# Splitting the first expert's weights inside the output stage of a one-core encoder layer

## The chip, the cores and the metric

The kernel runs on one core of a Trainium2 chip. The metric is the device time of one execution in microseconds (us), lower is better.

## What is computed

One layer of a streaming encoder, for a prompt of 1024 rows and a sample of 32 rows, all in fp32 with a model width of 1024. A conditioned RMSNorm, one input projection, two recurrent mixers, an output projection with gated residual, a second conditioned RMSNorm, a router that picks two of 16 experts for every row (first one of four groups, then two experts in it), the experts, and a last RMSNorm. The part that matters here:

```
h  = rmsnorm(x) * (1 + scale2) + shift2                # 1056 rows
for e in range(16):
    hid = silu(h @ W_gate[e]) * (h @ W_up[e])          # 1024 -> 512
    y  += combine[:, e] * (hid @ W_down[e])            # 512 -> 1024
x  = x + gate2 * y
```

## The kernel before

**fp32 as two parts.** TensorE multiplies in a faster reduced-mantissa fp32 format. To keep the precision, each operand is split: ScalarE copies the raw value into a tile of that format (the high part), VectorE subtracts the high part from the raw value (the low part), and each product is three matmuls (high x high, high x low, low x high). One expert has 6 MB of weights in twelve chunks of 128 x 1024 values. Two chunks make a pair, so there are six pairs: 0 and 1 are read by the first half of the gate/up product, 2 and 3 by the second half, 4 and 5 by the down product. The helper `split(x, p)` splits pair `p` of expert `x`; its ScalarE form writes `w_hi` and signals `hi_done`, its VectorE form waits for `hi_done`, writes `w_lo` and signals `lo_done`.

**The stages.** `phase_output` does the output projection for nine tiles of rows, tile by tile, and the routing in four groups of tiles. For each routing group VectorE computes places in a list in memory (`entry`), and GpSimd writes the row numbers there by two indirect DMAs a tile (L1453, "scatter" below); GpSimd ends the stage by waiting until all are in memory. SyncE (SP) loads the first expert's weights during this stage: chunks 0 to 5 in tiles 4 and 5 of the loop, chunks 6 to 11 after the last projection matmul. All engines meet at the end of the stage.

`phase_experts` then starts with this chain: SP loads the lists (L1852), GpSimd copies a column of them into `index` (L1883), GpSimd gathers 128 rows of h by an indirect DMA (L1887), TensorE transposes them (L2127), ScalarE makes `x_hi` (L1945), VectorE makes `x_lo` (L2064), and TensorE begins the products of expert 0 (L2226). Beside this chain ScalarE and VectorE split the six pairs of expert 0, in their own program order: ScalarE pairs 0 to 2, `x_high`, pairs 3 to 5; VectorE pairs 0 and 1, `x_low`, pair 2, pairs 3 to 5.

**The order of the loads.** The raw weights of all experts go through the same twelve buffers. SP loads pair `p` of expert `x` when `lo_done` says that pair `p` of expert `x - 1` was split, and when a second semaphore, `rest_pe`, says that TensorE has finished the "rest" tile of the expert before. (A rest tile holds the rows beyond 128 of an expert, 32 at a time, and is multiplied with the raw weights themselves, L2149 and L2167.) Expert 0 has no rest tile here. Each `load_chunk` issues two DMAs, so a pair takes four.

```
with sp.Fori(1, NE) as x:
    before = plan(sp, sp.snap(x + 64), 2 * NTOK // REST)
    for c in range(CH):
        if c % 2 == 0:
            ...
            sp.wait_ge(lo_done, split)
            carry(sp, idle)
            sp.wait_ge(rest_pe, turned)
            carry(sp, idle)
        load_chunk(sp, s, sp.snap(x * 1), c, raw[c], raw_in[c // 2])
```

Of the kernel before, what the change touches and what calls it, by code (L numbers as in the profile page):

```python
# [27 lines left out]
P = 128  # L28
D = 1024
# [1269 lines left out]
def phase_output(nc, s):  # L1299
# [5 lines left out]
    with ExitStack() as ctx:  # L1305
        sb, ps, sem = allocate(nc, ctx, "output")
        raw = s.raw
        w_rest = sb("w_hi", [P, KD - (CHUNKS - RAW), D], F32R)
# [31 lines left out]
        cleared, list_clear = sem("cleared"), sem("list_clear")  # L1340
# [37 lines left out]
        def _(sp):  # L1378
# [39 lines left out]
            for i in range(NT):  # L1418
                w = rows_of(i)
                if 0 < i < NT - 2:  # L1420
                    o_tile(i + 2)
                if 0 < i < NT - 1:
                    x_tile(i + 1)
                sp.wait_ge(h2_done, i + 1 if i < NT - 1 else NT + 1)
                at = ORDER[i] * P
                sp.dma_start(s.h_scr[at:at + w, :], h2[0:w, i % 2, :]).then_inc(h_stored, 16)
                if i == 4:

                    sp.wait_ge(lo_done, KD)
                    for c in range(3):  # L1430
                        load_chunk(sp, s, 0, c, raw[:, c], prefetched)
                if i == 5:

                    for c in range(3, RAW):
                        load_chunk(sp, s, 0, c, raw[:, c], prefetched)
                    sp.dma_start(s.x_scr, x_dec[:, :]).then_inc(prefetched, 16)
            sp.wait_ge(mm_done, 2 * NT)
            for c in range(RAW, CHUNKS):
                load_chunk(sp, s, 0, c, s.more[:, c - RAW], prefetched)
            sp.wait_ge(h_stored, 16 * NT)  # L1440
            sp.wait_ge(prefetched, 32 * CHUNKS + 16)
# [16 lines left out]
        def _(act):  # L1458
# [15 lines left out]

            def exponentials(group):

                lo, hi = GROUPS[group]
                act.wait_ge(less_max, group + 1)
                act.activation(ratio[:, 0:hi - lo], ratio[:, 0:hi - lo], ACT.Exp)
                act.activation(eq4[:, 0:hi - lo], eq4[:, 0:hi - lo], ACT.Exp).then_inc(exp_done, 1)  # L1480
# [7 lines left out]
            for i in range(NT):  # L1488
# [15 lines left out]
                for group, (_, end) in enumerate(GROUPS[:-1]):  # L1504
                    if i == end:
                        exponentials(group)
            for c in range(2):
                act.wait_ge(t_done, NT + c)
                act.activation(h2_t[:, 4 * c:4 * c + 4, :], ps_t[:, 4 * c:4 * c + 4, :], ACT.Copy).then_inc(t_read, 1)
            exponentials(len(GROUPS) - 1)  # L1510

# [78 lines left out]
        def _(dve):  # L1590
# [17 lines left out]
            def pick(N, one, e, value, x, iota):  # L1608
# [6 lines left out]
                then(dve.tensor_tensor(one, e, wide(col[:, 0:N], x.shape[2]), ALU.is_equal))  # L1615

# [87 lines left out]
            for i in range(NT):  # L1704
# [64 lines left out]
                for group, (_, end) in enumerate(GROUPS[:-1]):  # L1769
                    if i == end:  # L1770
                        choose(group)
            add_bias(NT - 1)
# [19 lines left out]
            dve.tensor_copy(s.slot[:, :, :], slot_f[:, :, :])  # L1792


def phase_experts(nc, s):

    CH = CHUNKS
    with ExitStack() as ctx:  # L1798
# [3 lines left out]
        w_hi = sb("w_hi", [P, CH, D], F32R)  # L1802
        w_lo = sb("w_lo", [P, CH, D], F32R)
# [47 lines left out]
        def _(sp):  # L1851
            sp.dma_start(lists[:, :], s.list_scr.rearrange("(p n) o -> p (n o)", p=P)).then_inc(lists_in, 16)  # L1852

            for n in range(CH // 2):
                sp.sem_inc(raw_in[n], 64)
# [75 lines left out]
        def _(act):  # L1931
            def split(x, p):

                if isinstance(x, int):
                    act.wait_ge(raw_in[p], 64)
                else:
                    act.wait_ge(raw_in[p], act.snap(x * 64 + 64))
                    act.wait_ge(used, act.snap(x * CH + (2 * p + 2 - CH)))
# [103 lines left out]
            for p in range(3):  # L2042
                split(0, p)
# [6 lines left out]
            for p in range(3, PAIRS):  # L2050
                split(0, p)
# [3 lines left out]
        def _(dve):  # L2055
# [54 lines left out]
            for p in range(2):  # L2110
                split(0, p)
            x_low(0)
            split(0, 2)
            rest_product(0)
            for p in range(3, PAIRS):
                split(0, p)
# [256 lines left out]
def build(nc, args, outs):  # L2373
    s = Shared()
    s.args, s.outs = args, outs
    with ExitStack() as ctx:
# [43 lines left out]
        phase_output(nc, s)  # L2420
# [5 lines left out]
        s.row_sets = [sem(f"row_set{n}") for n in range(SET_OF[-1] + 1)]  # L2426
        phase_experts(nc, s)
# [27 lines left out]
```

## Time and profile before

| | |
|---|---|
| median of 3 runs | 1153.13 us (1151.81 to 1155.33) |
| the profiled execution | 1147.19 us, of which the span in the trace is 1145.4 us |
| TensorE matmul | 1030.2 us busy, 90% of the span |
| VectorE | 734.3 us, 64% |
| ScalarE | 591.1 us, 52% |
| GpSimd | 245.7 us, 21% |
| expert stage in the trace | from 714.9 us to about 1090 us |

A row of the timeline has a start in microseconds from the start of the span, a duration, an engine, a line of the kernel, the operation, what it writes and reads, a count, and in brackets how long the engine had been idle before it and what ended that. PE is TensorE, DVE is VectorE, ACT is ScalarE, POOL is GpSimd; SPq and ACTq are the DMA-issuing sequencers of SP and ScalarE.

### The profile page before, as it was taken

What the parts mean: (1) busy time and instruction counts of PE and PEld (TensorE: products, weight loads), DVE (VectorE), ACT (ScalarE), POOL (GpSimd) and SP (SyncE); (2) the same over time, 40 slices, a digit from 0 to 9 for tenths busy, and PEclk for the clock granted to TensorE, in tenths of its full rate; (3) what the DMA queues carried; (4) which work ended last, traced back from release to release, by engine and by line L of the source; (5) the groups of instructions that cost most, each with busy time, mean ns of one, the idle gap of its engine ahead of it and who ended that gap; (6) DMA issues with size and microseconds to landing.
All of it is one profiled execution on the core that took longest, in us unless ns stands there. A gap on an engine that the chain in (4) does not pass through costs nothing. (4 is left out here: it accounts for less than half of the span.)

```text
span 1145.4 us, 25894 instructions
## 1 busy us (share of the span) xinstructions
PE 1030.2 (90%) x8560; PEld 849.6 (74%) x8561; DVE 734.3 (64%) x1315; ACT 591.1 (52%) x1154; POOL 245.7 (21%) x517
## 2 busy tenths in 40 slices
PE   4699999999999999999499994699899999999926
PEld 3598889978997889888377784478677776777712
DVE  3635783377635773577656666778876675777448
ACT  5644555455534554455622211767766665667343
POOL 0004530165104530453000113100210010101060
PEclk9999999999999999999799995799999999999978
DMA  8822342053215312242553443889999997999374
GB/s 306 267 78 80 86 116 75 27 133 93 66 38 151 96 39 70 79 122 94 160 168 95 148 135 129 270 296 369 369 338 319 321 321 260 333 320 356 124 291 190
DMA packets 202253, 209.88 MB, mean 183 GB/s; under 512 B 15596, under 2 KB 169060, under 8 KB 201892
## 3 DMA queue, kind: packets, MB, share of 16 engines
q1 hardware_dynamic: 184128, 177.17, 48.8%
q0 software_dynamic: 5712, 18.23, 4.5%
q10 hardware_dynamic: 12340, 13.44, 3.4%
q8 instruction: 55, 0.90, 0.3%
q14 instruction: 18, 0.15, 0.0%
HBM read 184.72 MB, written 24.08 MB: 182 GB/s over the span
## 5 line engine op out<-in xcount | busy, mean ns | idle before, releaser
L755 POOL TENSOR_TENSOR mixers_span<-early_two_rows 128x128 f32<-128x128 f32 (+1 forms) x244 | 116.7, 511 | 0.0
L2058 DVE TENSOR_TENSOR experts_w_lo<-all_raw,experts_w_hi 128x2048 fp32r<-128x2048 f32 x48 | 109.5, 2284 | 6.4 <-ACT experts_w_hi L1939 6.4
L2058 DVE TENSOR_TENSOR experts_w_lo<-all_raw_more,experts_w_hi 128x2048 fp32r<-128x2048 f32 x48 | 108.3, 2286 | 7.0 <-ACT experts_w_hi L1939 7.0
L978 PE MATMUL early_ps_proj<-early_w_hi,early_h_hi 128*128 128x512 f32 x256 | 106.7, 417 | 0.0
L2226 PE MATMUL experts_ps_g<-experts_w_hi,experts_x_hi 128*128 128x512 f32 x256 | 104.4, 408 | 2.2 <-DVE experts_x_lo L2064 2.2
L2227 PE MATMUL experts_ps_g<-experts_w_lo,experts_x_hi 128*128 128x512 f32 x256 | 100.5, 392 | 1.7 <-issue 1.7
L980 PE MATMUL early_ps_proj<-early_w_hi,early_h_lo 128*128 128x512 f32 x256 | 101.0, 395 | 0.0
L979 PE MATMUL early_ps_proj<-early_w_lo,early_h_hi 128*128 128x512 f32 x256 | 100.8, 394 | 0.0
L2228 PE MATMUL experts_ps_g<-experts_w_hi,experts_x_lo 128*128 128x512 f32 x256 | 100.6, 393 | 0.0
L1939 ACT ACTIVATE experts_w_hi<-all_raw 128x2048 fp32r<-128x2048 f32 x48 | 91.5, 1911 | 12.8 <-DMA all_raw<-in_W_up_e_dram 8.9
L1939 ACT ACTIVATE experts_w_hi<-all_raw_more 128x2048 fp32r<-128x2048 f32 x48 | 91.6, 1913 | 4.1 <-DMA all_raw_more<-in_W_up_e_dram 3.5
L1883 POOL COPY experts_index<-experts_lists 128x1 int32 (+2 forms) x25 | 21.2, 846 | 280.2 <-PE experts_ps_x L2127 191.3
L956 PE MATMUL early_ps_proj<-early_h_hi,early_w_hi 128*128 128x352 f32 x240 | 78.2, 326 | 3.0 <-POOLq L722 2.2
L1112 DVE TENSOR_TENSOR early_w_lo<-all_raw,early_w_hi 128x1024 fp32r<-128x1024 f32 x30 | 35.6, 1221 | 69.7 <-ACT early_w_hi L773 69.7
L958 PE MATMUL early_ps_proj<-early_h_hi,early_w_lo 128*128 128x352 f32 x240 | 77.1, 321 | 0.0
L957 PE MATMUL early_ps_proj<-early_h_lo,early_w_hi 128*128 128x352 f32 x240 | 77.0, 321 | 0.0
L2226 PEld LDWEIGHTS experts_ps_g<-experts_w_hi,experts_x_hi 128*128 128x128 f32 x256 | 48.5, 189 | 14.7 <-issue 4.7
L2228 PEld LDWEIGHTS experts_ps_g<-experts_w_hi,experts_x_lo 128*128 128x128 f32 x256 | 48.4, 189 | 12.6 <-issue 2.0
L1554 PE MATMUL output_ps_o<-output_w_lo,output_o_hi 128*128 128x512 f32 (+1 forms) x144 | 56.7, 394 | 0.0
L2245 PE MATMUL experts_ps_y<-experts_w_hi,experts_h_hi 128*128 128x512 f32 x128 | 52.7, 412 | 4.4 <-DVE experts_h_lo L2092 3.1
L980 PEld LDWEIGHTS early_ps_proj<-early_w_hi,early_h_lo 128*128 128x128 f32 x256 | 48.1, 188 | 11.3
L978 PEld LDWEIGHTS early_ps_proj<-early_w_hi,early_h_hi 128*128 128x128 f32 x256 | 48.4, 189 | 10.1 <-issue 1.6
(360 smaller groups left out, 2598.4 us busy)
## 6 DMA issues: line engine op xcount, KB each, us to landing
all_raw_more<-in_W_down_e_dram SPq DMA_DIRECT2D x128, 256.0 KB, 6.0
all_raw<-in_W_gate_e_dram SPq DMA_DIRECT2D x96, 256.0 KB, 6.1
all_raw<-in_W_up_e_dram SPq DMA_DIRECT2D x96, 256.0 KB, 6.9
all_raw<-in_W_in_dram SPq DMA_DIRECT2D x32, 512.0 KB, 5.1
all_raw<-in_W_ada_dram SPq DMA_DIRECT2D x32, 512.0 KB, 5.2
condition_w_ada_in<-in_W_ada_dram SPq DMA_DIRECT2D x4, 2048.0 KB, 13.2
all_raw_more<-in_W_gate_e_dram SPq DMA_DIRECT2D x32, 256.0 KB, 3.9
all_raw_more<-in_W_up_e_dram SPq DMA_DIRECT2D x32, 256.0 KB, 4.2
```

The source lines that it names most:

```text
L755: last = pool.tensor_tensor(span[:, c, 0:w].rearrange("p (b l) -> p b l", l=2 * h), pairs, pairs[:, :, h - 1:h].broadcast_to([P, w // (2 * ...
L956: pe.matmul(out, whi, xhi, start=(k == 0), stop=False)
L957: pe.matmul(out, whi, xlo, start=False, stop=False)
L958: last = pe.matmul(out, wlo, xhi, start=False, stop=(k == KD - 1))
L978: pe.matmul(out, xhi, whi, start=(k == 0), stop=False)
L979: pe.matmul(out, xhi, wlo, start=False, stop=False)
L980: last = pe.matmul(out, xlo, whi, start=False, stop=(k == KD - 1))
L1939: act.activation(w_hi[:, 2 * p:2 * p + 2], raw_pair[p], ACT.Copy).then_inc(hi_done, 1)
L2058: dve.tensor_tensor(w_lo[:, 2 * p:2 * p + 2], raw_pair[p], f32(w_hi[:, 2 * p:2 * p + 2]), ALU.subtract).then_inc(lo_done, 1)
L2226: pe.matmul(out, x_hi[:, k, :], w_hi[:, c, at], start=(k == 0), stop=False)
L2227: pe.matmul(out, x_hi[:, k, :], w_lo[:, c, at], start=False, stop=False)
L2228: ins = pe.matmul(out, x_lo[:, k, :], w_hi[:, c, at], start=False, stop=(k == KD - 1))
```

## The change

The two weight tiles of the expert stage, `w_hi` and `w_lo`, get fixed places that the output stage knows too (over output-stage tiles that are no longer read at that point). In the last tile of the output stage, ScalarE makes all six high parts of expert 0 with `first_high`: pair 0 before its two last copies of `h2_t`, pairs 1 and 2 after them, pairs 3 to 5 after the last `exponentials`. VectorE makes two of the six low parts with `first_low`: pair 0 ahead of the last `add_bias`, pair 1 as its last instruction of the stage. The loads of expert 0 signal a semaphore for each pair (`slot_in`, 64 a pair) in place of one for all. In the expert stage ScalarE has no split of expert 0 left and only raises `hi_done` by 6; VectorE raises `lo_done` by 2, then splits pairs 2 and 3 ahead of `x_low` and pairs 4 and 5 behind it. The loop of SP is not edited.

```diff
@@ phase_output
+        with nc.sbuf_tensor("experts_w_hi", [P, CHUNKS, D], F32R) as s.expert_hi:
+            with nc.sbuf_tensor("experts_w_lo", [P, CHUNKS, D], F32R) as s.expert_lo:
+                pass
+        first_hi, first_lo = s.expert_hi, s.expert_lo
...
@@ SP, for chunks 0-2, 3-5 and 6-11 alike
-                        load_chunk(sp, s, 0, c, raw[:, c], prefetched)
+                        load_chunk(sp, s, 0, c, raw[:, c], s.slot_in[c // 2])
...
-            sp.wait_ge(prefetched, 32 * CHUNKS + 16)
+            sp.wait_ge(prefetched, 16)
@@ ScalarE
+            def first_high(p):
+
+                act.wait_ge(s.slot_in[p], 64)
+                act.activation(first_hi[:, 2 * p:2 * p + 2], s.slot_pairs[p], ACT.Copy).then_inc(first_split, 1)
...
+            act.wait_ge(mm_done, 2 * NT)
+            first_high(0)
             for c in range(2):
                 act.wait_ge(t_done, NT + c)
                 act.activation(h2_t[:, 4 * c:4 * c + 4, :], ps_t[:, 4 * c:4 * c + 4, :], ACT.Copy).then_inc(t_read, 1)
+            first_high(1)
+            first_high(2)
             exponentials(len(GROUPS) - 1)
+            for p in range(3, CHUNKS // 2):
+                if p == 5:
+                    act.wait_ge(h2_done, NT + 1)
+                first_high(p)
@@ VectorE
+            def first_low(p):
+
+                dve.wait_ge(first_split, p + 1)
+                dve.tensor_tensor(first_lo[:, 2 * p:2 * p + 2], s.slot_pairs[p], f32(first_hi[:, 2 * p:2 * p + 2]),
+                                  ALU.subtract)
...
+            first_low(0)
             add_bias(NT - 1)
             choose(len(GROUPS) - 1)
             enter(len(GROUPS) - 1)
...
             dve.tensor_copy(s.slot[:, :, :], slot_f[:, :, :])
+            first_low(1)
@@ phase_experts, SP
-            for n in range(CH // 2):
-                sp.sem_inc(raw_in[n], 64)
@@ phase_experts, ScalarE
             act.dma_start(s.y_scr[SLOTS:SLOTS + P, 0:P], ident).then_inc(y_stored, 16)
-            for p in range(3):
-                split(0, p)
+            act.sem_inc(hi_done, PAIRS)
             x_high(0)
...
-            for p in range(3, PAIRS):
-                split(0, p)
             experts(act, tile)
@@ phase_experts, VectorE
-            for p in range(2):
-                split(0, p)
+            dve.sem_inc(lo_done, 2)
+            split(0, 2)
+            split(0, 3)
             x_low(0)
-            split(0, 2)
+            split(0, 4)
             rest_product(0)
-            for p in range(3, PAIRS):
-                split(0, p)
+            split(0, 5)
             experts(dve, tile)
```

## Rows read from the trace of the kernel before

**Rows 1.** Windows: stretch, length, busy time by engine, granted clock, DMA share, GB/s.

```profile
714.90:726.50 11.60, 1.97 (x8) 1.57 (x9) 6.06 (x5) 8.75 (x7) 2.08 (x4) 0.50 0.59 174
...
775.00:800.00 25.00, 24.43 (x115) 19.97 (x113) 21.21 (x16) 18.61 (x17) 1.89 (x2) 1.00 1.07 372
```

**Rows 2.** The page's costliest groups: the high part of a pair of weights.

```profile
L1939 ACT ACTIVATE experts_w_hi<-all_raw 128x2048 fp32r<-128x2048 f32 x48 | 91.5, 1911 | 12.8 <-DMA all_raw<-in_W_up_e_dram 8.9
```

**Rows 3.** Timeline of the end of the output stage, all engines.

```profile
695.36 0.60 ACT L1509 ACTIVATE output_h_t<-output_ps_t 128x512 f32<-128x512 f32 x1 [2.83 <-PE output_ps_t L1575]
...
697.03 0.17 DVE L1683 TENSOR_TENSOR output_entry<-output_place,output_beyond 128x6 int32<-128x6 f32 x1
...
697.48 0.86 POOL L1453 DMA_INDIRECT list_scratch<-output_token,output_entry  x1 [24.70 <-DVE output_entry L1683]
...
699.71 0.18 DVE L1620 TENSOR_TENSOR output_logits<-output_ps_l,output_b_route 128x20 f32<-128x20 f32 x1 [2.51 <-PE output_ps_l L1581]
...
704.66 0.20 ACT L1479 ACTIVATE output_ratio<-output_ratio 128x2 f32<-128x2 f32 x1 [7.86 <-DVE output_eq L1651]
...
708.54 0.96 POOL L1453 DMA_INDIRECT list_scratch<-output_token,output_entry  x1 [3.97 <-DVE output_entry L1683]
...
711.59 0.17 DVE L1792 CAST all_slot<-output_slot_f 128x18 int32<-128x18 f32 x1
712.36 0.96 POOL L1453 DMA_INDIRECT list_scratch<-output_token,output_entry  x1 [0.30 <-issue]
714.90 0.33 SPq L1852 DMA_DIRECT2D experts_lists<-list_scratch  x1
...
714.93 0.37 ACTq L2041 DMA_DIRECT2D y_scratch<-all_consts_sb  x1
```

**Rows 4.** Line L1453, the two last scatters of the stage: from start to landing.

```profile
DMA to landing us min/median/max: 2.1/2.1/2.2
```

**Rows 5.** Timelines of the start of the expert stage, and SP's next expert.

```profile
717.69 0.18 POOL L1883 COPY experts_index<-experts_lists 128x1 int32<-128x1 int32 x1 [4.36 <-DMA experts_lists<-list_scratch]
...
718.14 1.01 POOL L1887 DMA_INDIRECT experts_x_rows<-h_scratch,experts_index  x1 [0.27 <-POOL experts_index L1883]
...
720.84 0.40 SPq L1289 DMA_DIRECT2D all_raw<-in_W_gate_e_dram  x1
...
722.34 1.97 PE L2127 MATMUL experts_ps_x<-all_consts_sb,experts_x_rows 128*128 128x128 f32 x8 [15.48 <-DMA experts_x_rows<-h_scratch,experts_index]
...
726.50 0.79 PE L2226 MATMUL experts_ps_g<-experts_w_hi,experts_x_hi 128*128 128x512 f32 x1 [2.19 <-DVE experts_x_lo L2064]
728.99 0.59 PE L2227 MATMUL experts_ps_g<-experts_w_lo,experts_x_hi 128*128 128x512 f32 x1 [1.69 <-issue]
...
746.23 0.40 SPq L1289 DMA_DIRECT2D all_raw<-in_W_gate_e_dram  x1
```

**Rows 6.** Timelines of GpSimd and VectorE: a scatter beside a VectorE operation, routing group 1.

```profile
666.16 1.23 DVE L1741 TENSOR_TENSOR output_h<-all_x_mid,output_mod 128x1024 f32<-128x1024 f32 x1
...
666.50 1.73 POOL L1453 DMA_INDIRECT list_scratch<-output_token,output_entry  x1 [22.13 <-DVE output_entry L1683]
```

**Rows 7.** Timelines of VectorE and GpSimd: the index copy beside a low part, expert 0.

```profile
736.61 2.28 DVE L2058 TENSOR_TENSOR experts_w_lo<-all_raw,experts_w_hi 128x2048 fp32r<-128x2048 f32 x1
...
736.69 2.25 POOL L1883 COPY experts_index<-experts_lists 128x1 int32 x1 [10.01 <-PE experts_ps_x L2136]
```

**Rows 8.** Line L1887, all 25 gathers of the expert stage.

```profile
L1887 POOL DMA_INDIRECT experts_x_rows<-h_scratch,experts_index x25: 883/972/1007, 718.1 to 1056.8; - x25
...
DMA to landing us min/median/max: 4.2/6.7/8.6
```

**Rows 9.** Line L1887, the gather that starts at 751.13 alone.

```profile
DMA to landing us min/median/max: 6.0/6.0/6.0
```

**Rows 10.** Waits: SP in 726 to 775 us, and TensorE's weight loads from 714 us.

```profile
SPq L144 <- PE experts_ps_rest L2149: 5.4, 1, 5.4
...
PEld experts_ps_y L2245 <- DVE experts_w_lo L2058: 6.0, 7, 1.7
```

More of the change, by code:

```diff
@@ L1339, in phase_output @@
         t_done, t_read, l_done, l_read = sem("t_done"), sem("t_read"), sem("l_done"), sem("l_read")
-        cleared, list_clear = sem("cleared"), sem("list_clear")
+        cleared, list_clear, first_split = sem("cleared"), sem("list_clear"), sem("first_split")
         route, exp_done, both_done, counted = sem("route"), sem("exp_done"), sem("both_done"), sem("counted")
@@ L1430, in _ @@
                     for c in range(3):
-                        load_chunk(sp, s, 0, c, raw[:, c], prefetched)
+                        load_chunk(sp, s, 0, c, raw[:, c], s.slot_in[c // 2])
                 if i == 5:
                     for c in range(3, RAW):
-                        load_chunk(sp, s, 0, c, raw[:, c], prefetched)
+                        load_chunk(sp, s, 0, c, raw[:, c], s.slot_in[c // 2])
                     sp.dma_start(s.x_scr, x_dec[:, :]).then_inc(prefetched, 16)
@@ L1438, in _ @@
             for c in range(RAW, CHUNKS):
-                load_chunk(sp, s, 0, c, s.more[:, c - RAW], prefetched)
+                load_chunk(sp, s, 0, c, s.more[:, c - RAW], s.slot_in[c // 2])
             sp.wait_ge(h_stored, 16 * NT)
-            sp.wait_ge(prefetched, 32 * CHUNKS + 16)
+            sp.wait_ge(prefetched, 16)
         @block.gpsimd
@@ L1801, in phase_experts @@
         raw, raw_pair, raw_in = s.slots, s.slot_pairs, s.slot_in
-        w_hi = sb("w_hi", [P, CH, D], F32R)
-        w_lo = sb("w_lo", [P, CH, D], F32R)
+        w_hi, w_lo = s.expert_hi, s.expert_lo
+        sb("w_hi_place", [P, CH, D], F32R)
+        sb("w_lo_place", [P, CH, D], F32R)
         x_rows = sb("x_rows", [P, D])
@@ L1932, in split @@
             def split(x, p):
[L1934 to L1938, printed above, removed]
+                act.wait_ge(raw_in[p], act.snap(x * 64 + 64))
+                act.wait_ge(used, act.snap(x * CH + (2 * p + 2 - CH)))
                 act.activation(w_hi[:, 2 * p:2 * p + 2], raw_pair[p], ACT.Copy).then_inc(hi_done, 1)
@@ L2419, in build @@
         s.more = sb("raw_more", [P, CHUNKS - RAW, D])
-        phase_output(nc, s)
         more = s.more
@@ L2426, in build @@
         s.row_sets = [sem(f"row_set{n}") for n in range(SET_OF[-1] + 1)]
+        phase_output(nc, s)
         phase_experts(nc, s)
```

## The prediction

> **What bounds the kernel now.** I read the page first: TensorE is busy 90% of the span, so a change can only shorten what TensorE waits for, or lengthen it. The chain that ended last lies wholly in the combine stage and says nothing of the edit. So I read the timeline around the end of the output stage and the start of the expert stage, then the waits and windows of the expert stage.
>
> The windows show where TensorE is idle. From 714.9 to 726.5 us it is busy 1.97 of 11.60 us, and its granted clock is 0.50, which is 1.2 GHz [rows 1]. This is the stretch that the change works on. In the timeline [rows 5] the reader is to follow one chain. The lists are issued at 714.90 [rows 3]. GpSimd copies the index at 717.69, when they have landed. The gather is issued at 718.14 and its rows arrive at 722.34, when TensorE starts the transposes. After x_hi and x_lo the products start at 726.50, released by x_lo. No split of a weight is a link of it: both low parts that VectorE made before x_lo were ready by then, and ScalarE was waiting for TensorE's transposes. Splitting earlier therefore shortens nothing here.
>
> Nor is there anything to win behind it. TensorE waits for low parts 6.0 us in seven places over the whole expert stage [rows 10], and none of them is in expert 0, whose pair 2 was ready long before the second half wanted it.
>
> The chain in front is the same in kind: the last scatter starts at 712.36 and lands 2.1 us later [rows 3, 4], at 714.46, and the stage ends 0.44 us after it, at 714.90. VectorE was done at 711.76 [rows 3], so the scatter sets the end of the output stage.
>
> **Removed.** ScalarE loses six copies of 1.91 us [rows 2] and VectorE two subtractions of 2.28 us [rows 7] from the start of the expert stage. Neither is on the chain, so the gain is 0. What could hide a gain is the pause of TensorE between 726.50 and 728.99, marked "issue" [rows 5]: nothing that the profile shows is late there, so I leave it unchanged. If it comes from traffic beside it, it could shrink by at most its 1.69 us; the lower bound takes this in.
>
> **Added on ScalarE.** Six copies of 1.91 us. The first goes into 2.83 us of idle time before 695.36, two into 7.86 us before 704.66, and three after 704.95 end at about 710.7, before 714.90 [rows 2, 3]. All are hidden. If pair 5 landed late they would have 4.2 us to spare. Price 0.
>
> **Added on VectorE, pair 0.** It follows the operation that ends at 697.20 and takes 2.28 us, to about 699.5; the logits that VectorE waits for come at 699.71 after 2.51 us of idle time [rows 3, 7]. Hidden, with 0.2 us to spare. But look at GpSimd: its first scatter of group 2 starts at 697.48, while this subtraction runs.
>
> **A GpSimd instruction that starts during such a VectorE operation is held.** The scatter at 666.50 takes 1.73 us where the others take 0.96. VectorE's operation with both inputs in on-chip memory (SBUF) ran from 666.16 to 667.39, and the scatter ended 0.84 us after that end [rows 6]. The index copy at 736.69 takes 2.25 us where it takes 0.18 at 717.69, and ends at 738.94, 0.05 us after VectorE's low part ends at 738.89 [rows 5, 7]; I found the same for each of the index copies that start during a low part (eleven of the 25). A GpSimd operation that starts first or together with VectorE's is not held: the gather at 718.14 took 1.01 us beside a low part [rows 5].
>
> The Trainium skill (SBUF — State Buffer, Who interferes with whom) says the same of the copy: a VectorE instruction with two SBUF inputs shares a read port with GpSimd, and whichever comes second waits for the whole instruction. The trace agrees, 2.25 against 0.18 us. But the page infers that writing descriptors for an indirect DMA is not disturbed by tensor_tensor. By that, the 1.5 us term below would be 0; the 1.73 us scatter says otherwise, so I go by the row.
>
> For pair 0 this costs nothing. Six scatters slip by 2.0 us at most (699.5 less 697.48), and GpSimd then has 3.97 us of idle time before 708.54 [rows 3].
>
> **Term 1, pair 1 on VectorE: +1.5 us.** It starts when the last cast ends, at about 711.74, and runs 2.28 us to 714.0. The last scatter wants to start at 712.36 [rows 3], inside it. By the row of 666.50 it ends 0.84 us after VectorE, at 714.84, where it now ends at 713.32. The landing and the end of the stage follow, 714.90 to about 716.4. VectorE itself, done at 714.0, holds nobody. Bounds: 0, if this scatter isn't held, and 1.8.
>
> **Term 2, pairs 2 and 3 on VectorE ahead of x_low: +2.0 us.** All times from here are counted from the start of the stage (before, 714.90). VectorE no longer waits for ScalarE's copies, only for the six signals. ScalarE issues its DMA at +0.03 [rows 3], so the signals come at about +0.4, and the two subtractions run from +0.45 to +2.7 and on to +4.95. The index copy wants to start at +2.79 (717.69) and meets the second: held to +5.0. The gather follows 0.27 us later, as before, at +5.3 against +3.24 (718.14). If instead the signals came only behind ScalarE's other work, at +1.3, the copy is held by the first subtraction to +3.6 and the gather by the second to +5.8, and it would end at +6.65 against +4.25, 2.4 us later; if the copy waits for both, 2.85. Lower bound 0, if the two engines miss each other.
>
> **Term 3, SP's loads beside the gather: +1.8 us.** SP's loop isn't edited, but its wait is: `lo_done` is 2 at once, so the loads of expert 1's pairs 0 and 1 go out from about +0.5, where the first went at +5.94 (720.84) [rows 5], and pair 2 follows at about +2.7. Before, the first gather had the DMA engines nearly to itself and landed 4.2 us after its start, the shortest of 25; their median is 6.7 and the longest 8.6 [rows 8]. The nearest row is the gather at 751.13, which started 4.9 us after SP began an expert's loads at 746.23 and landed in 6.0 [rows 5, 9]. In the new kernel the distance is about 4.8. So I take 6.0, which is 1.8 more, with bounds 0 and 4.4. The lists are issued ahead of the loads; if they came 0.3 us later, term 2 covers it, because the copy is held anyway.
>
> **Sum.** 1.5 + 2.0 + 1.8 = +5.3 us. Behind the first product everything moves as a whole. ScalarE's high parts of expert 1 wait for TensorE to release the tiles, and SP's loads of expert 2 wait for TensorE's rest tile of expert 1, 5.4 us [rows 10], so the head start of expert 1's loads ends there. The profiled execution took 1147.19 us (span 1145.4 and 1.8 around it) and would take 1152.5. The runs' median is 1153.13, 5.9 above the profiled one; on it the forecast is 1158.4 us, 0.46% slower. Differences under 0.3% (3.5 us) can't be told from no change here.
>
> **Rivals.**
> 1. *Only part of the holding happens.* The scatter isn't held or the copy falls between the two subtractions, while the loads still slow the gather. For it: the start of the copy and the seam between the subtractions are 0.1 us apart by my working. Against it: both engines are busy back to back from +0.45 to +4.95. Sum 1.8 to 3.3 us, 1155 to 1156.5.
> 2. *The new work is hidden.* The gather lands as before, because the loads are spread over the engines, and the pause at 726.50 shrinks. For it: before, the DMA engines were busy 0.59 of this stretch [rows 1]. Against it: 4.2 is the minimum of all gathers. Sum -1 to +1 us, about 1153.
> 3. *The transfers, not TensorE, set the end of the expert stage: faster.* From 775 to 800 us the DMA share is 1.07 at 372 GB/s [rows 1]. If the loads ran without a break from expert 1 on, the end would follow their start: 5.4 us earlier (+5.94 to +0.5), less the 1.5 us of term 1, and terms 2 and 3 would vanish in TensorE's waits. That is -3.9 us, 1149.2. It decides only if SP never waits for TensorE between experts 1 and 2. The 5.4 us wait of SP speaks against it, and so does TensorE's mere 6.0 us on low parts [rows 10].
>
> **How the numbers follow.** My forecast has 0.60, of which 0.58 lies above 3.5 us. Rival 1 has 0.20, of which 0.04 lies above it, and rival 2 has 0.14, all within 0.3%. Rival 3 has 0.06. So slower 0.62, same 0.32, faster 0.06. The range for the likeliest case runs from 3.6 to 8.8 us (1.5 + 2.85 + 4.4), 1156.7 to 1161.9. For eight in ten it has to take in rivals 1 and 2 down to about -0.6 us: 1152.5 to 1162.
>
> **What the new profile would show.** Term 1: the last scatter of L1453 takes about 2.5 us and ends 0.84 us after VectorE's low part; L1852 starts at about 716.4. Term 2: the first index copy takes about 2.2 us and ends with a low part of VectorE. Term 3: SP's first load is within about 1 us of the lists, and the first gather takes 6 us to land. Then TensorE's first product stands 11.6 + 3.8 = 15.4 us behind the start of the stage, and SP's wait for the rest tile of expert 1 has grown, with the rest of the stage shifted and not shorter. The prediction is wrong if the copy keeps 0.18 us or the gather 4.2, or if the stage from the first product on gets shorter than before.

## The result and the profile after

The changed kernel takes 1157.49 us in the median of 8 runs (1156.03 to 1161.15), the kernel before 1153.05 us (8 runs, 1150.59 to 1155.33). The ratio of the runs is 1.0042 with a 95% interval of 1.0025 to 1.0059, which is 4.8 us slower (2.9 to 6.8); the two medians lie 4.4 us apart. The profiled execution took 1156.09 us, of which the span is 1154.3 us. It is 8.9 us more than the 1147.19 us of the one before, which lies below all eight runs of its kernel, so this pair of profiles overstates the change. More on that below.

The timeline of the changed kernel, where its routing group 2 ends and its expert stage begins, columns as in [rows 3, 5]:

```profile
697.33 2.28 DVE L1637 TENSOR_TENSOR experts_w_lo<-all_raw,experts_w_hi 128x2048 fp32r<-128x2048 f32 x1
697.69 2.66 POOL L1457 DMA_INDIRECT list_scratch<-output_token,output_entry  x1 [24.73 <-DVE output_entry L1706]
...
708.70 0.96 POOL L1457 DMA_INDIRECT list_scratch<-output_token,output_entry  x1 [2.11 <-DVE output_entry L1706]
...
711.85 2.28 DVE L1637 TENSOR_TENSOR experts_w_lo<-all_raw,experts_w_hi 128x2048 fp32r<-128x2048 f32 x1
712.52 2.44 POOL L1457 DMA_INDIRECT list_scratch<-output_token,output_entry  x1 [0.30 <-issue]
716.54 0.33 SPq L1878 DMA_DIRECT2D experts_lists<-list_scratch  x1
...
717.02 2.29 DVE L2076 TENSOR_TENSOR experts_w_lo<-all_raw,experts_w_hi 128x2048 fp32r<-128x2048 f32 x1 [2.89 <-ACTq L2063]
718.38 0.40 SPq L1289 DMA_DIRECT2D all_raw<-in_W_gate_e_dram  x1
...
719.23 2.28 DVE L2076 TENSOR_TENSOR experts_w_lo<-all_raw_more,experts_w_hi 128x2048 fp32r<-128x2048 f32 x1
719.25 2.30 POOL L1907 COPY experts_index<-experts_lists 128x1 int32<-128x1 int32 x1 [4.29 <-DMA experts_lists<-list_scratch]
...
721.83 1.00 POOL L1911 DMA_INDIRECT experts_x_rows<-h_scratch,experts_index  x1 [0.28 <-POOL experts_index L1907]
...
729.01 1.97 PE L2145 MATMUL experts_ps_x<-all_consts_sb,experts_x_rows 128*128 128x128 f32 x8 [22.00 <-DMA experts_x_rows<-h_scratch,experts_index]
...
733.25 0.79 PE L2244 MATMUL experts_ps_g<-experts_w_hi,experts_x_hi 128*128 128x512 f32 x1 [2.27 <-DVE experts_x_lo L2082]
...
736.61 0.59 PE L2245 MATMUL experts_ps_g<-experts_w_lo,experts_x_hi 128*128 128x512 f32 x1 [2.57 <-issue]
```

Read it as one chain again. The last scatter takes 2.44 us where it took 0.96 [rows 3], because VectorE's new low part runs over it until 714.13; it ends at 714.96, and the stage ends at 716.54. The index copy takes 2.30 us in place of 0.18 [rows 5] and ends with the second low part. The gather starts 5.29 us behind the lists (before 3.24) and its rows reach TensorE 7.18 us later (before 4.2). The first product stands 16.71 us behind the start of the stage, where it stood 11.60.

The windows of the changed kernel, columns as in [rows 1]:

```profile
716.54:721.80 5.26, 0.00 (x0) 0.00 (x0) 4.49 (x2) 1.28 (x1) 2.30 (x1) 0.50 0.58 176
721.80:729.00 7.20, 0.00 (x0) 0.00 (x0) 0.00 (x0) 0.00 (x0) 1.00 (x1) 0.50 0.99 331
733.25:742.00 8.75, 6.18 (x14) 4.77 (x15) 4.08 (x2) 0.50 (x1) 0.10 (x1) 0.50 0.67 208
742.00:750.00 8.00, 8.00 (x41) 6.31 (x41) 3.76 (x4) 5.43 (x6) 3.23 (x2) 0.99 0.21 81
```

While the gather runs (second row) no compute engine does anything else, and the DMA engines are busy 0.99: everybody waits for 512 KB of rows (128 rows of 4 KB), which share the 331 GB/s of this stretch with expert 1's weights. In the third row the granted clock stays at 0.50 (1.2 GHz) until 742, 8.8 us behind the first product, where it was back 5.5 us behind it before (row of before: the products start at 726.50).

```profile
732.00:737.00 5.00, 5.00 (x28) 3.92 (x27) 3.79 (x4) 3.07 (x3) 0.31 (x1) 1.00 0.98 325
```

This difference of the clock isn't one of the two kernels. In a second profile of the changed kernel (e8) the clock is back 6.3 us behind the first product, and in three more profiles that have the expert stage of the kernel before (e5, e6, e9) 7.0, 7.6 and 6.6 us behind it.

At the first product TensorE is 6.75 us late in these two traces (733.25 against 726.50), at the second product 7.62, and 8.8 at the index copy that follows (745.52 against 736.69). Farther on the difference varies, and at the end of the span it is 8.9.

### The profile page after: what moved, and what is told of

Read it like the earlier page. It is cut to its first block and busy times, and to the rows that moved or that the text cites. A ratio compares the mean times of both kernels' runs of the same rounds, so it can differ in the third digit from the quotient of the medians.

```text
span 1154.3 us, 25892 instructions
## 1 busy us (share of the span) xinstructions
PE 1034.0 (90%) x8560; PEld 852.0 (74%) x8561; DVE 734.0 (64%) x1315; ACT 590.5 (51%) x1154; POOL 249.8 (22%) x517
## 5 line engine op out<-in xcount | busy, mean ns | idle before, releaser
L2076 DVE TENSOR_TENSOR experts_w_lo<-all_raw,experts_w_hi 128x2048 fp32r<-128x2048 f32 x46 | 105.0, 2283 | 2.9 <-ACTq L2063 2.9
L1960 ACT ACTIVATE experts_w_hi<-all_raw 128x2048 fp32r<-128x2048 f32 x45 | 86.0, 1910 | 17.2 <-PE experts_ps_g L2246 9.4
L1960 ACT ACTIVATE experts_w_hi<-all_raw_more 128x2048 fp32r<-128x2048 f32 x45 | 86.1, 1914 | 3.1 <-DMA all_raw_more<-in_W_up_e_dram 2.7
L2245 PEld LDWEIGHTS experts_ps_g<-experts_w_lo,experts_x_hi 128*128 128x128 f32 x256 | 49.0, 191 | 9.1
```

The costliest lines, as they stand in the source:

```text
L1960: act.activation(w_hi[:, 2 * p:2 * p + 2], raw_pair[p], ACT.Copy).then_inc(hi_done, 1)
L2076: dve.tensor_tensor(w_lo[:, 2 * p:2 * p + 2], raw_pair[p], f32(w_hi[:, 2 * p:2 * p + 2]), ALU.subtract).then_inc(lo_done, 1)
L2245: pe.matmul(out, x_hi[:, k, :], w_lo[:, c, at], start=False, stop=False)
```

## The experiments

The theory to test is the sum of the prediction: the tail low part holds the last scatter (term 1), the low parts ahead of x_low hold the index copy (term 2), the early loads slow the gather (term 3). Ratios are to the kernel before, in runs on the same chip.

### One term at a time

**e1_no_tail_low**: the low part of pair 1 is made in the expert stage again. **e2_low_behind_x**: no low part of the expert stage ahead of x_low. **e3_loads_behind_gather**: SP loads expert 1 once the gather has landed. **e4_all_three**: all of these.

```diff
 # e1 (VectorE)
-            first_low(1)
...
-            dve.sem_inc(lo_done, 2)
+            dve.sem_inc(lo_done, 1)
+            split(0, 1)
             split(0, 2)
-            split(0, 3)
             x_low(0)
+            split(0, 3)
 # e2 (VectorE)
             dve.sem_inc(lo_done, 2)
+            x_low(0)
             split(0, 2)
             split(0, 3)
-            x_low(0)
 # e3 (SP, ahead of its loop)
+            sp.wait_ge(x_in, 16)
# e4: e3's line and no first_low(1); x_low(0) ahead of the low parts of pairs 1, 2 and 3
```

> The changed kernel without VectorE's low part of pair 1 at the end of the output stage; VectorE makes the low parts of pairs 1 and 2 ahead of x_low in the expert stage. Holding theory: the last scatter takes 0.96 us again and the expert stage starts at about 715.0 us in place of 716.54; the index copy is still held for about 2.3 us, because two subtractions still stand ahead of x_low. Time 1.5 us below the changed kernel, about 1156. Rival (the longer scatter comes from the memory traffic of that moment): the last scatter stays near 2.4 us and nothing moves.

> The changed kernel with all four low parts of VectorE behind x_low. Holding theory: the index copy takes 0.18 us and the gather starts 3.3 us after the start of the stage in place of 5.3, the landing still takes 6 to 7.2 us because the loads are beside it, and the first product stands 2.0 us earlier, 14.7 us behind the start of the stage. Time 2 us below the changed kernel, about 1155.5. Rival (the late index copy comes from the lists' landing or the loads): the copy stays long. Second rival: low parts made later hold TensorE in expert 0, which would show as waits for experts_w_lo before 760 us.

> The changed kernel, but SP waits until the first gather has landed before it loads expert 1. Traffic theory: the gather lands 4.2 us after its start in place of 7.2, and the first product stands 3.0 us earlier (13.7 us behind the start of the stage); the index copy is held as before. Time 3 us below the changed kernel, about 1154.5. Rival (the gather is slow for another reason): landing stays near 7. Rival (expert 1 needs the early loads): ScalarE or TensorE waits for weights of expert 1 and gives the 3 us back. The pause at the second product (3.4 us in the changed kernel, 2.5 before) should fall back to 2.5 if traffic makes it.

> The changed kernel with all three undone: no low part of pair 1 in the output stage, no low part ahead of x_low, SP's loads of expert 1 behind the landing of the first gather. All six high parts and one low part are still made in the output stage. If the three terms are the whole loss, the first product stands 11.6 us behind a start at 715 us, and the time is that of the kernel before within 0.1 to 0.2% (1153), not below it, because the removed splits were not on the path. If freeing ScalarE and VectorE is worth anything, it comes out below 1153.

Measured, with the marks read from the timelines. "Scatter" is how long the last one took. Times with a plus are counted from the start of the stage, which is the issue of the lists. "Landing" is from the gather's start to TensorE's transposes. "Tenth down" is the start of TensorE's tenth product with the down weights of expert 0, a later point of the same program.

| kernel | ratio [95%] | median, before | scatter | gather starts | landing | first product | second | tenth down |
|---|---|---|---|---|---|---|---|---|
| before | 1 | | 0.96 | +3.24 | 4.20 | +11.60 | +14.09 | +35.66 |
| changed | 1.0042 [1.0025, 1.0059] | 1157.49, 1153.05 | 2.44 | +5.29 | 7.18 | +16.71 | +20.07 | +42.35 |
| e1 | 0.9995 [0.9971, 1.0020] | 1154.02, 1154.00 | 0.96 | +5.29 | 7.22 | +16.67 | +17.56 | +38.01 |
| e2 | 1.0018 [1.0000, 1.0037] | 1157.03, 1154.00 | 2.44 | +3.32 | 7.06 | +14.54 | +15.29 | +40.49 |
| e3 | 1.0022 [1.0002, 1.0041] | 1157.21, 1154.00 | 2.44 | +5.29 | 4.23 | +13.69 | +14.57 | +39.93 |
| e4 | 1.0013 [0.9992, 1.0033] | 1155.64, 1154.00 | 0.96 | +3.25 | 4.40 | +11.81 | +12.40 | +40.48 |

Up to the landing each edit moves its own column and no other: the scatter by 1.48 us, the gather's start by 2.0, its landing by 2.8 to 3.0. The timeline of e2 shows the copy free of the low parts and the gather still slow beside the loads; that of e3 shows the reverse:

```profile
724.08 0.18 POOL L1907 COPY experts_index<-experts_lists 128x1 int32<-128x1 int32 x1 [4.44 <-DMA experts_lists<-list_scratch]
724.53 1.01 POOL L1911 DMA_INDIRECT experts_x_rows<-h_scratch,experts_index  x1 [0.27 <-POOL experts_index L1907]
731.59 1.97 PE L2145 MATMUL experts_ps_x<-all_consts_sb,experts_x_rows 128*128 128x128 f32 x8 [19.90 <-DMA experts_x_rows<-h_scratch,experts_index]
```

```profile
724.01 2.17 POOL L1908 COPY experts_index<-experts_lists 128x1 int32<-128x1 int32 x1 [4.42 <-DMA experts_lists<-list_scratch]
726.45 1.00 POOL L1912 DMA_INDIRECT experts_x_rows<-h_scratch,experts_index  x1 [0.27 <-POOL experts_index L1908]
730.68 1.97 PE L2146 MATMUL experts_ps_x<-all_consts_sb,experts_x_rows 128*128 128x128 f32 x8 [19.05 <-DMA experts_x_rows<-h_scratch,experts_index]
```

So the three mechanisms are shown in the traces, one by one. The times don't add up as the terms do. e1 should win back 1.5 us of the change's loss and is as fast as the kernel before; e4 undoes everything up to the first product and doesn't get below the kernel before. The intervals of e1 and e4 overlap, so which of them is faster isn't shown. The timeline of e4 says where its lead at the first product goes:

```profile
726.83 0.79 PE L2245 MATMUL experts_ps_g<-experts_w_hi,experts_x_hi 128*128 128x512 f32 x1 [2.20 <-DVE experts_x_lo L2082]
...
742.82 2.14 PE L2168 MATMUL experts_ps_rest<-all_raw,experts_rest_x 128*32 128x256 f32 x34 [1.51 <-DMA all_raw_more<-in_W_up_e_dram]
...
749.48 0.79 PE L2264 MATMUL experts_ps_y<-experts_w_hi,experts_h_hi 128*128 128x512 f32 x1 [3.01 <-issue]
```

and its windows, behind that last row:

```profile
749.50:755.50 6.00, 6.00 (x19) 5.08 (x20) 0.44 (x2) 0.92 (x3) 0.24 (x2) 0.51 1.01 334
756.00:765.00 9.00, 8.69 (x39) 6.79 (x37) 7.46 (x5) 7.00 (x6) 0.42 (x1) 1.00 0.87 290
```

TensorE waits 1.5 us for weights of expert 1, which SP now loads later. Then, ahead of the first down product, it stands 3.0 us at "issue"; within this pause the granted clock falls to 0.50, and it stays there until 755.4, 5.9 us behind the down product's start. From the first to the tenth down product TensorE takes 6.0 us, where it takes 3.3 at a clock of 1.00. The kernel before pauses there too, for 1.3 us, and keeps its clock. So e4, 4.9 us ahead of e1 at the first product, is 2.5 us behind it at the tenth down product. Take this pause together with the stretch from the first product's start to the second's: 2.5 and 1.3 us before, 3.4 and 0.9 in the changed kernel, 0.9 and 0.6 in e1, 0.6 to 0.9 and 2.9 to 3.0 in e2 to e4. e1 has the smallest sum, 1.5 us against 4.2 in the changed kernel. That is 2.7 us beside the 1.5 us of term 1, together 4.2; the two ratios lie 5.4 us apart (0.0047 of 1153), with 2 to 3 us of uncertainty on each.

### Which VectorE operation holds a scatter

The row of [rows 6] had both of VectorE's inputs in SBUF. Two idle subtractions, whose result nobody reads, are put at VectorE's end of the output stage of the kernel before: in **e5_before_two_sbuf_ops** both inputs are in SBUF, in **e6_before_two_psum_ops** the first is in PSUM (matmul result memory).

```diff
             dve.tensor_copy(s.slot[:, :, :], slot_f[:, :, :])
+            for n in range(2):
+                # e5
+                dve.tensor_tensor(spare[:, n], s.x_mid[:, ORDER[NT - 1], :], gain[:, :], ALU.subtract)
+                # e6
+                dve.tensor_tensor(spare[:, n], ps_t.rearrange("p k l -> p (k l)"), gain[:, :], ALU.subtract)
```

> The kernel before, plus two idle subtractions of 128 x 1024 values at the end of VectorE's output stage, both inputs in SBUF, 1.23 us each (the result goes to a spare tile and is used by nobody). Holding theory: the last scatter (wants to start at 712.36) is held. If GpSimd gets its turn at the seam between the two (about 712.95) it ends 0.84 us later at 713.8 and the stage starts 0.45 us later; if it waits for both (714.15) it ends at 715.0 and the stage starts 1.7 us later. Rival: an indirect DMA is not held by a subtraction: 0.96 us and no shift.

> The same two idle subtractions, with the first input in PSUM and only the second in SBUF. Holding theory: an operation with one SBUF input does not hold GpSimd; the last scatter takes 0.96 us and the stage starts at 714.9 as before. Rival (any long VectorE operation holds GpSimd, or the stage waits for VectorE's end): it is as late as with two SBUF inputs.

The timelines of e5, then of e6:

```profile
714.64 2.35 DVE L1795 TENSOR_TENSOR output_spare<-all_x_mid,output_gain 128x1024 f32<-128x1024 f32 x2
...
715.33 1.37 POOL L1454 DMA_INDIRECT list_scratch<-output_token,output_entry  x1 [0.30 <-issue]
```

```profile
713.96 2.35 DVE L1795 TENSOR_TENSOR output_spare<-output_ps_t,output_gain 128x1024 f32<-128x1024 f32 x2
...
714.64 0.96 POOL L1454 DMA_INDIRECT list_scratch<-output_token,output_entry  x1 [0.30 <-issue]
```

Both start inside VectorE's work. With an input in PSUM the scatter takes its 0.96 us. With both in SBUF it takes 1.37 us: the first subtraction ends after about 1.2 us, near 715.86, and the scatter ends at 716.70, 0.84 us after that seam, as in [rows 6], though the second one has begun. The stage starts 0.4 us later for it. The times, 1.0001 [0.9979, 1.0024] and 0.9997 [0.9979, 1.0014] (1152.25 and 1152.26 against 1152.33 us), can't show so little; the rows can.

### The clock

**e7_tensor_kept_busy** is e4 with idle matmuls, whose results nobody reads, ahead of the gather's landing.

```diff
 # TensorE, end of the output stage
+            pe.wait_ge(gated, NT + 1)
+            for _ in range(30):
+                pe.matmul(ps_o[0][:, 0, 0:P], ident, ident, start=True, stop=True)
 # TensorE, start of the expert stage
+            for _ in range(28):
+                pe.matmul(ps_r[:, 0:P], ident, ident, start=True, stop=True)
             turn_x(16, 0)
```

> The kernel with all three terms undone, plus idle matmuls of 128 x 128 (results unused): 30 at TensorE's end of the output stage and 28 at its start of the expert stage, so that TensorE is busy until the gather lands. If the slow first products come from the granted clock, the clock is 1.00 at the first product in place of 0.50, and the 20 products at the lower clock and the transposes take about half: 2 to 3 us less, which would put the kernel below the one before (about 1150.5). Rival: the pause at the second product (2.5 us) is not a matter of the clock and stays; the idle matmuls run past the landing of the gather and delay the transposes by what they overrun.

Measured: 1156.46 against 1152.33 us, 1.0043 [1.0024, 1.0062]. The windows and the timeline of e7:

```profile
716.00:730.00 14.00, 9.92 (x84) 9.35 (x84) 1.77 (x3) 2.37 (x3) 2.54 (x5) 1.00 0.29 77
730.00:740.00 10.00, 10.00 (x42) 7.86 (x42) 10.00 (x5) 2.31 (x2) 1.20 (x2) 0.83 0.87 256
```

```profile
726.47 1.09 PE L2149 MATMUL experts_ps_x<-all_consts_sb,experts_x_rows 128*128 128x128 f32 x8 [1.46 <-DMA experts_x_rows<-h_scratch,experts_index]
```

The clock is 1.00 during the wait, and the transposes take 1.09 us in place of 1.97. So the low clock there comes from the idleness. But it falls again from 730 to 733 and from 747 to 750, and the time is 3.5 us worse than that of e4 by the ratios. The rows show some of it. The idle matmuls at the end of the output stage run until 718.10, past the last scatter, and the stage starts 2.19 us behind the end of that scatter, where it is 1.58 us in e4: 0.6 us. The index copy starts 0.4 us later behind the stage's start (3.22 against 2.80 us). And TensorE waits longer for what doesn't come sooner, the weights of expert 1:

```profile
747.20 3.68 PE L2171 MATMUL experts_ps_rest<-all_raw,experts_rest_x 128*32 128x256 f32 x34 [3.08 <-DMA all_raw_more<-in_W_up_e_dram]
```

That is 3.08 us in place of the 1.51 of e4, and the rest tile starts at +28.72 against +27.80, so nothing of the faster clock is left by then. The first down product is at +35.45 against +34.46, which with the later start makes 1.6 us. The rest of the 3.5 stays open.

### The changed kernel and the kernel before, once more

> The changed kernel once more, to see which of its stretches repeat. From the start of the expert stage: index copy held for about 2.3 us, gather at +5.3, landing 7.2, first product at +16.7. If the pause before the second product belongs to the kernel it is 3.4 us again; if it is a matter of the moment it can be as short as the 0.6 to 0.9 us of the variants.

> The kernel before once more, one look: index copy 0.18 us, gather at +3.24, landing 4.2, first product at +11.6, pause before the second product 2.3 to 2.6 us, pause before the down product 1.3 us.

**e8_after_again** gives 1157.88 against 1151.97 us, 1.0047 [1.0027, 1.0068], and the marks of the changed kernel again: scatter 2.44, gather at +5.29, landing 7.23, products at +16.69 and +20.04, tenth down product at +41.12. The pause of 3.4 us ahead of the second product came again too (3.35), so it belongs to the kernel and not to the moment. **e9_before_again**, one profiled execution of 1154.93 us, doesn't give the marks of the kernel before. Its timeline:

```profile
722.02 0.18 POOL L1883 COPY experts_index<-experts_lists 128x1 int32<-128x1 int32 x1 [4.45 <-DMA experts_lists<-list_scratch]
722.38 4.49 DVE L2058 TENSOR_TENSOR experts_w_lo<-all_raw,experts_w_hi 128x2048 fp32r<-128x2048 f32 x2 [6.36 <-ACT experts_w_hi L1939]
722.48 3.08 POOL L1887 DMA_INDIRECT experts_x_rows<-h_scratch,experts_index  x1 [0.27 <-POOL experts_index L1883]
...
729.75 1.97 PE L2127 MATMUL experts_ps_x<-all_consts_sb,experts_x_rows 128*128 128x128 f32 x8 [18.64 <-DMA experts_x_rows<-h_scratch,experts_index]
```

Here VectorE's first low part begins 0.10 us before the gather, the gather is held (3.08 us for 1.01), and the first product stands at +14.76. The holding is 2.1 us of the 3.2 that are lost. The other 1.1 are the loads: SP's first load goes out at 725.05, before the held gather ends at 725.56, and the landing takes 7.27 us, where e10 below, held nearly as long but without loads beside it, has 6.18. In the profiled execution of before both started at 718.14, and the gather wasn't held. So the kernel before has the conflict itself, in some executions: in one of the four profiles that have its expert stage (before, e5, e6, e9). My sum was made against an execution that had won this race; one that lost it is 3.2 us nearer to the changed kernel. These four stand at +35.66, +36.74, +36.62 and +38.87 at the tenth down product, the changed kernel at +42.35 and +41.12. The last scatter, too, started at 712.36 in before, at 714.64 to 716.62 in e5, e6 and e9, and at 712.52 and 713.27 in the changed kernel, which is work ahead of the change. So the profile of before was a fast one in more than one place. That is how two profiles can differ by 8.9 us and the runs by 4.8.

### Low parts placed clear of the gather

If holding is the cost, a kernel whose VectorE starts after GpSimd should keep what ScalarE's early splits save and beat the kernel before. All three have no tail low part.

**e10_low_between**: VectorE waits for a signal that GpSimd gives behind the gather's instruction. **e11_clear_of_gather**: VectorE waits for the gather's landing, makes pair 1, then x_low. **e12_before_clear**: the same in the kernel before, without the change. In e10 and e11 SP waits for the landing as in e3.

```diff
 # e10 (GpSimd)
             gather(slice(0, 1), P, 1)
+            pool.sem_inc(gathered, 1)
 # e10 (VectorE)
+            dve.wait_ge(gathered, 1)
+            split(0, 1)
             split(0, 2)
+            x_low(0)
             split(0, 3)
...
 # e11 (VectorE)
+            dve.wait_ge(x_in, 16)
+            split(0, 1)
+            x_low(0)
             split(0, 2)
...
 # e12 (VectorE, kernel before)
-            for p in range(2):
-                split(0, p)
+            dve.wait_ge(x_in, 16)
+            split(0, 0)
             x_low(0)
+            split(0, 1)
             split(0, 2)
```

> The changed kernel with no low part of pair 1 in the output stage; in the expert stage VectorE waits until GpSimd has issued the gather, then makes the low parts of pairs 1 and 2 while the gather flies, then x_low and pairs 3 to 5; SP's loads of expert 1 wait for the landing of the gather. By the three terms the first product stands 11.6 us behind the start of the stage, as before, and expert 1's pairs 0 to 2 are on their way earlier than with all low parts behind x_low, so that TensorE no longer waits 1.5 us for weights in expert 1's rest tile. If nothing else counts it equals the kernel before or beats it by 1 to 2 us (the shorter pause before the second product). Rival: the pause moves to the down product (3.0 us there in three variants, with a fall of the granted clock behind it) and the time stays at 1.001 to 1.002 of before.

> The changed kernel with nothing of VectorE beside GpSimd: no low part of pair 1 in the output stage, and in the expert stage VectorE waits for the landing of the first gather, makes the low part of pair 1, then x_low, then pairs 2 to 5; SP's loads of expert 1 wait for the landing too. Holding theory: scatter 0.96 us, index copy 0.18 us, gather unheld at about 1.0 us and landed after 4.2 us, first product at +11.6. The variant before it released VectorE by a signal of GpSimd's sequencer, and VectorE was 0.18 us ahead of the gather and held it (2.99 us); that should be gone. If the loads of expert 1 are early enough the time is that of the kernel before or 1 to 2 us below (before holds its own gather in some executions). Rival: the 3 us pause ahead of the down product and the fall of the clock behind it come again, and the time stays 1 to 3 us above.

> The kernel before with one edit: VectorE's first low part waits for the landing of the first gather (then pair 0, x_low, pair 1 and the rest as before). Holding theory: the gather is never held (1.0 us), where one of four looks at the kernel before showed 3.08 us; the first product is always at +11.6. If the held executions count and the later loads of expert 1 (first at about +10 in place of +5.9) cost nothing, it is about 1 us faster than before. Rival: expert 1's rest tile waits for its weights, as with the loads held back in the changed kernel (1.5 us), and the time is 1 to 3 us above before.

| kernel | ratio [95%] | median, before | gather's operation | landing | first product | second | tenth down |
|---|---|---|---|---|---|---|---|
| e10 | 1.0024 [1.0004, 1.0044] | 1156.09, 1151.97 | 2.99 us | 6.18 | +13.63 | +14.22 | +40.06 |
| e11 | 0.9997 [0.9978, 1.0015] | 1151.68, 1152.48 | 1.00 us | 4.57 | +12.04 | +13.07 | +38.67 |
| e12 | 1.0019 [0.9995, 1.0044] | 1152.29, 1152.48 | 1.00 us | 4.19 | +11.58 | +12.43 | +38.24 |

The timelines of e10, then of e11:

```profile
722.09 4.49 DVE L2077 TENSOR_TENSOR experts_w_lo<-all_raw,experts_w_hi 128x2048 fp32r<-128x2048 f32 x2 [6.23 <-POOLq L1928]
722.27 2.99 POOL L1911 DMA_INDIRECT experts_x_rows<-h_scratch,experts_index  x1 [0.27 <-POOL experts_index L1907]
```

```profile
719.19 1.00 POOL L1911 DMA_INDIRECT experts_x_rows<-h_scratch,experts_index  x1 [0.27 <-POOL experts_index L1907]
...
723.74 2.29 DVE L2076 TENSOR_TENSOR experts_w_lo<-all_raw,experts_w_hi 128x2048 fp32r<-128x2048 f32 x1 [10.96 <-DMA experts_x_rows<-h_scratch,experts_index]
```

GpSimd's signal, though it stands behind the gather in the program, released VectorE 0.18 us before the gather's operation began, so e10 made the conflict it was to avoid. e11 avoids it and is as fast as the kernel before, not faster: it saves nothing ahead of the first product (+12.04 against +11.60), as was to be expected from [rows 5], and pauses 2.9 us ahead of the down product much as e4 does. e12 has no conflict either, and no gain: its rival came true, TensorE waits 1.95 us for weights of expert 1 and pauses 3.09 us ahead of the down product.

```profile
744.96 2.14 PE L2150 MATMUL experts_ps_rest<-all_raw,experts_rest_x 128*32 128x256 f32 x34 [1.95 <-DMA all_raw_more<-in_W_up_e_dram]
...
751.71 0.49 PE L2246 MATMUL experts_ps_y<-experts_w_hi,experts_h_hi 128*128 128x512 f32 x1 [3.09 <-issue]
```

Its runs spread from 1149.25 to 1159.25 us, so an effect of 1 us either way can't be seen in them. No version here beats the kernel before.

## Why the prediction was right

Predicted 1158.4 us and slower; measured 1157.49. Point by point:

- **What bounds it.** Right. Six copies and two subtractions less at the start of the expert stage moved no link of the chain: in e4 (+11.81), e11 (+12.04) and the changed kernel (+16.71) the first product comes no earlier than before (+11.60).
- **ScalarE's copies and pair 0 on VectorE: 0.** Right. The held scatter of group 2 took 2.66 us, and GpSimd still had 2.11 us of idle time before 708.70 (3.97 before, [rows 3]). In e4, which keeps all of this work, the last scatter starts at 712.48 (before 712.36).
- **Term 1, +1.5 us.** Measured 2.44 less 0.96, that is 1.48 us, with the scatter ending 0.83 us after VectorE; e1 to e3 switch it off and on. The row of 666.50 was the right one to go by. The Trainium skill (SBUF — State Buffer, Who interferes with whom) infers that descriptor writing is left alone by tensor_tensor; the 2.44 us measured in place of 0.96 say otherwise.
- **Term 2, +2.0 us.** Measured 5.29 less 3.24, 2.05 us, and the gather starts at +5.29 in all four profiles with two low parts ahead of x_low (changed, e8, e1, e3). The copy took 2.30 us for 0.18; on the copy the trace agrees with the same section. The two engines were as close as feared: the low part of pair 3 began 0.02 us before the copy. The count in the prediction was too low: in the trace of before fifteen of the 25 index copies start during a low part, not eleven, and all fifteen end 0.05 us behind it.
- **Term 3, +1.8 us: mis-sized.** Measured 2.98 us (7.18 less 4.20), and 2.8 to 3.0 between the kernels with and without the early loads. This is the step whose size was wrong. I took the gather at 751.13, 6.0 us [rows 9]; the median of all 25, 6.7 [rows 8], would have been nearer, and by the landing SP had issued 16 of expert 1's 24 transfers. The row was also less like this case than I said: the first load came at +1.84 us and not at +0.5, so the gather started 3.45 us behind it and not 4.8. The lists weren't slowed by the loads: the copy starts at +2.71, before at +2.79.
- **Sum.** The three terms measured make 1.48 + 2.05 + 2.98 = 6.5 us, and the two traces show the first product 6.75 us later, at +16.71 where the prediction had +15.4. The ratio of the runs gives 4.8. Two things can lie between, which the prediction missed. The kernel before pays part of this itself where its gather is held (3.2 us in e9); how often that happens in its timed runs isn't known. And the pauses of TensorE at "issue", with the clock behind some of them, change with the edits by as much as the terms: I left the pause at 726.50 "unchanged", and from first to second product it was 2.5 us before, 3.4 in the changed kernel and 0.5 to 1.0 in eight of the variants. That the forecast of 5.3 us came so near is partly luck: one term was too small, and the profile of before, against which the terms were worked out, was of an execution that had won its race.
- **Behind the first product** I expected a plain shift. It is one only roughly: 6.75 us at the first product and 8.8 some 12 us later, in the one pair of traces. SP's wait for the rest tile of expert 1 grew as said, from 5.4 us [rows 10] to 7.0. The row of the changed kernel's waits, 733 to 783 us:

```profile
SPq L144 <- PE experts_ps_rest L2167: 7.0, 1, 7.0
```

- **Rivals.** Rival 1 (only part of the holding) falls: scatter and copy were held in both profiles of the changed kernel. Rival 2 falls with the landing of 7.2 us, rival 3 with SP's wait. The early loads are worth something in part of the variants: with the loads behind the gather and one low part made by x_low, TensorE waits 1.5 to 3.1 us for weights of expert 1 (e4, e12, e7); with two or more low parts made by then it doesn't (e3, e10, e11). Rival 3 had this in the right direction and much too large.

**Open.** What the pauses of TensorE in its first pass through the expert loop wait for, and why they move between two places. TensorE's program is the same in the changed kernel and in e1 to e4. The changed kernel showed the same pauses twice, so they go with the kernel. The pauses, 1.5 to 4.2 us in sum, and the low clock that came with a pause of 3 us in e2 to e4, are of the size to explain why the ratios put e1 5.4 us below the changed kernel and e4 only 3.3, though e4 has the earlier first product: at the tenth down product e1 is 2.5 us ahead of e4. But a pause of 3 us doesn't always bring the low clock (in e12 the clock stayed at 1.00), the intervals of e1 and e4 overlap, and no run set the pauses by themselves. So this is an argument from the rows and not shown.

## What to carry to other kernels

Work that is moved off an engine's busy stretch gains only if it was a link of the chain that TensorE waits for; look first at what ended the wait, and then at every engine that will run beside the new place, GpSimd's tiny instructions above all. A VectorE operation of 2.3 us with both inputs in SBUF costs nothing by itself and 2 us if it starts just before a GpSimd instruction on the chain, so where two such starts lie within 0.1 us in one trace, profile the same kernel a few more times before building a sum on it. A semaphore wait that is satisfied earlier starts transfers earlier: ask what they will run beside.

## What the runs showed that was not expected

- GpSimd's indirect DMAs are held by VectorE, not only its copies: 2.44, 2.66, 2.99 and 3.08 us in place of 0.86 to 1.01, each time for what was left of the VectorE operation and 0.7 to 0.9 us more. With one VectorE input in PSUM it was 0.96, and at a seam between two VectorE operations GpSimd gets in (1.37).
- Being close doesn't decide alone: a gather that started together with a low part wasn't held (718.14 before), an index copy 0.02 us behind the start of one was (changed kernel).
- A signal of GpSimd placed behind an indirect DMA was seen 0.18 us before that DMA's operation started (e10).
- A gather of 512 KB that wasn't held landed 4.2 to 4.6 us after its start when no loads, or only late ones, were beside it, and after 7.1 to 7.2 us beside loads, with 331 GB/s in all.
- Around a TensorE pause of 3 us at "issue", with matmuls on both sides, the granted clock fell to 0.50 for 6.8 us in e4 and for 3.4 us in e2, e3, e10 and e11. In e12, with a pause of 3.1 us, it stayed at 1.00.
